# The sample tile seventeenth, the weight chunks in ScalarE's queue, and written order tables

**Profile.** The page is one execution under the profiler, slowest core; times in us unless marked ns, Lnnn a source line. Parts: engine busy times, 40 slices in busy tenths (PEclk is TensorE's granted clock), DMA queues, the critical chain, the costliest instruction groups (busy, mean ns, idle before and its releaser), DMA issues.

```text
span 947.2 us, 33893 instructions; the slowest of 8 cores (937.2 to 947.2 us)
## 1 busy us (share of the span) xinstructions
PE 876.2 (92%) x12992; PEld 622.0 (66%) x12992; DVE 647.8 (68%) x1263; ACT 588.5 (62%) x1175; POOL 243.5 (26%) x435
## 2 busy tenths in 40 slices
PE   2878999999999999999999999999999999998974
PEld 1766756676676677777776677777777766675631
DVE  3477677667677677777777767777777767677732
ACT  3665667566676666666666676666666666665532
...
GB/s 271 308 325 263 185 106 128 121 119 127 105 139 105 139 121 130 122 127 119 132 133 133 126 149 106 124 128 115 118 133 127 120 158 131 144 77 145 134 96 78
DMA packets 271151, 134.22 MB, mean 142 GB/s; under 512 B 249360, under 2 KB 257808, under 8 KB 267792
## 3 DMA queue, kind: packets, MB, share of 16 engines
...
...
## 4 chain that ended last, share of the span: by engine, by line
PE 72%; DMA 13%; DVE 5%; issue 3%; ACT 3%; POOL 1%; SPq 1%; DVEq 0%; ACTq 0%; POOLq 0%
PE bk L597 28%; PE bk L693 10%; PE bk L592 10%; DMA PT<-Pe 6%; PE bk L680 6%; PE bk L683 6%; PE scores L632 4%; PE pv L660 3%; PE bk L703 2%; DMA late<-late 2%; PE scores L640 2%; DMA VC<-wa 2%; DMA xr<-xa 1%; ACT Pe L818 1%; DVE nm L990 1%
## 5 line engine op out<-in xcount | busy, mean ns | idle before, releaser
L597 PE MATMUL bk<-xsT,Win 128*128 128x128 bf16 x6336 | 382.7, 220 | 8.9 <-DVE Win L894 5.5
L597 PEld LDWEIGHTS bk<-xsT,Win 128*128 128x128 bf16 x6336 | 361.7, 98 | 20.3 <-issue 10.5
L818 ACT ACTIVATE Pe<-scores,nm 128x640 bf16<-128x640 f32 (+4 forms) x264 | 199.0, 757 | 126.8 <-DVE nm L990 116.7
L990 DVE TENSOR_REDUCE nm<-scores 128x1 f32<-128x640 f32 (+4 forms) x264 | 196.5, 775 | 37.1 <-PE scores L640 35.6
L693 PE MATMUL bk<-Wg,late 128*128 128x512 bf16 x528 | 127.2, 384 | 6.5 <-DMA late<-late 5.9
L592 PE MATMUL bk<-Win,xsT 128*128 128x512 bf16 x528 | 125.3, 383 | 0.4 <-DVE u L947 0.2
L1133 POOL TENSOR_TENSOR xr<-xr,gt 128x512 f32<-128x512 f32 x66 | 83.8, 1270 | 82.1 <-DVE gt L1034 80.7
L1099 POOL TENSOR_TENSOR st<-st,cst 128x1 f32<-128x1 f32 x99 | 21.2, 214 | 270.9 <-ACT late L824 125.5
L1034 DVE SCALAR_TENSOR_TENSOR gt<-gt,bk 128x512 f32<-128x512 f32 x66 | 44.9, 682 | 65.2 <-ACT gt L835 63.4
L693 PEld LDWEIGHTS bk<-Wg,late 128*128 128x128 bf16 x528 | 49.6, 99 | 60.6 <-issue 11.9
L1022 DVE SCALAR_TENSOR_TENSOR xr<-bk,st,xr 128x512 f32<-128x512 f32 x66 | 49.4, 748 | 52.2 <-PE bk L683 52.2
(11 more groups left out here) (122 smaller groups left out, 1080.0 us busy)
## 6 DMA issues: line engine op xcount, KB each, us to landing
...
VC<-wa SPq DMA_DIRECT2D x5, 1024.0 KB, 14.3
...
PT<-Pe SPq DMA_TRANSPOSE x132, 3.8
```

What stands on the lines that cost most here:

```text
L597: i = T_.matmul(bank[:, 128 * j:128 * j + 128], lhsT=Win[:, d, f:f + 128], rhs=X[:, d, :], start=(d == 0), stop=(d == 7), skip_group_check ...
L818: S_.activation(out=Pe[:, j % 2, lo // 128:5, e, :], in_=scores_ps[:, e, lo:640].rearrange("p (b k) -> p b k", k=128), func=AF.Exp, bias=n ...
L990: V_.tensor_reduce(out=nm[:, n % 2, h:h + 1], in_=scores_ps[:, e, keys_from(n):640], axis=mybir.AxisListType.X, op=ALU.max, negate=True).t ...
```

**Starting point.**

| what | before |
|---|---|
| timed executions, us | 953.27, 953.75, 955.64 |
| median, us | 953.75 |
| span of the profiled execution (core 7, the slowest), us | 947.2 |
| spans of the eight cores, us | 937.2 to 947.2 |
| TensorE busy, us (share of the span) | 876.2 (92%) |
| VectorE, ScalarE, GpSimd busy | 68%, 62%, 26% |
| TensorE busy in 0 to 30 us, warm-up products included | 10.1 of 30 |
| TensorE busy in 40 to 60 us | 14.1 of 20 |
| TensorE busy in 80 to 100 us | 15.9 of 20 |
| TensorE busy in 500 to 700 us | 200.0 of 200 |
| TensorE busy in 900 to 910 us | 3.7 of 10 |
| DMA moved | 134.2 MB, 300 GB/s and more from 10 to 80 us, 122 to 132 GB/s in the middle |

**Computes.**

```python
xn = rmsnorm(x, norm_in)
h, bg, cg, zc, q, k, v, za = project_in(xn, w_in)
u = cg * h
yc = bg * short_conv(u_ext, conv_w, S) * jax.nn.silu(zc)
...
ya = band_attention(qc, k_band, v_band, rel, valid, rel_bias).reshape(B, S, D_ATT)
ya = ya * jax.nn.silu(za)
...
x = x + merge_out(yc, ya, norm_conv, norm_att, w_out)
x = per_layer_embed(x, p, ple_norm, w_ple_gate, w_ple_proj)
```

**Change tried.** The sample tile becomes number 16 of 0 to 32 (the host puts its rows there and takes them out again). The ring of keys and values is indexed by an ordinal that skips it, so tile 17 goes on from tile 15; the masks in the score banks are set for the sample tile and set back after it; the convolution history is carried around it. The 25 weight chunks are issued by ScalarE, between its other units. `make_plan` and its tables of due times are gone; in their place stand written orders for all five engines. Two waits between consecutive tiles are added, on `rf` and on `fin`. The arithmetic of a tile is the same.

```diff
-SAMPLE = 32
+SAMPLE = 16
...
-PERIOD = 25.63
-
-LOOK = {"PE": 0.0, "ACT": 0.0, "DVE": 0.0, "POOL": 0.23, "SP": 0.6}
-EARLY = {"PE": 58.11, "ACT": 35.04, "DVE": 60.0, "POOL": 41.17, "SP": 41.03}
...
-LOADER = "SP"
+LOADER = "ACT"
...
+KEPT = [SAMPLE, NT - 4, NT - 3, NT - 2, NT - 1]
+
+
+def ordinal(n):
+
+    return n - 1 if n > SAMPLE else n
...
+def earlier_reader(n):
+
+    if n == SAMPLE + 1:
+        return SAMPLE
+    if ordinal(n) < RING:
+        return None
+    return n - 3 if n == SAMPLE + 2 else n - 2
...
-ORDERS, START, END, TURNS, EV_USES = make_plan()
...
+def order(text):
+
+    out = []
+    for word in text.split():
+        what, at = word.split("_")
+        n, _, j = at.partition(".")
+        if what[0] == "P":
+            out.append(("P", int(n), what[1]))
         else:
+            out.append((what, int(n), int(j or 0)))
+    return out
...
+PE_ORDER = order("""
+    X_0 X_1 X_2 X_3 Pq_0 Pq_1 Pq_2 Pk_0 S_0 Pq_3 S_0.1 Pk_1 S_0.2 Pv_0 S_0.3 Pk_2 V_0 V_0.1 S_1 Pv_1 Ph_0 V_0.2 Ph_1 S_1.1 V_0.3 Pv_2 Pc_0 S_1.2 Pc_1 S_1.3 Ph_2 Pa_0 Pa_1 Pc_2 Pk_3 V_1 S_2 V_1.1
...
+ACT_ORDER = order("""
+    sqx_0 sqx_1 scx_0 L_0 scx_1 L_1 sqx_2 L_2 sqx_3 scx_2 L_3 scx_3 L_4 W_1 W_3 W_5 W_7 W_9 W_11 L_5 q_0 L_6 W_13 W_15 q_1 L_7 L_8 q_2 k_0 W_17 W_19 e_0 e_0.1 L_9 W_21 e_0.2 q_3 e_0.3 W_23 e_0.4
+    e_0.5 L_10 W_25 k_1 W_27 e_0.6 e_0.7 W_29 L_11 W_31 W_33 k_2 W_35 e_1 e_1.1 L_12 W_37 W_39 h_0 e_1.2 L_13 e_1.3 h_1 W_41 L_14 e_1.4 e_1.5 W_43 W_45 W_47 L_15 a_0 h_2 L_16 e_1.6 W_49 e_1.7 a_1
...
+POOL_ORDER = order("""
...
+    rx_19 gx_15 cv_0.2 hist_18 cv_0.3 cv_2.3 cv_3.3 gx_15.1 rf_15 rr_16 rm_16 rr_17 rx_20 gx_16 hist_19 pT_17 gx_16.1 rf_16 rm_17 rr_18 gx_17 pT_18 hist_20 rx_21 gx_17.1 pT_19 rm_18 rf_17 rr_19
...
+SP_ORDER = order("""
+    x_0 x_1 x_2 rel_0 x_3 TQ_0 TQ_0.1 TQ_0.2 TQ_0.3 TQ_1 TQ_1.1 TQ_1.2 TQ_1.3 TQ_2 x_4 Ty_0 TQ_2.1 Tx_4 TQ_2.2 TQ_2.3 Ty_1 TQ_3 TQ_3.1 Tm_0 gain_0 Ty_2 TQ_3.2 TQ_3.3 Tm_1 TQ_4 ystore_0 TQ_4.1 x_5
...
+                if n in (0, SAMPLE, SAMPLE + 1):
+                    PE.wait_ge(s_mask, {0: 1, SAMPLE: 2, SAMPLE + 1: 3}[n])
...
+            def mask_prompt_again():
+
+                DVE.wait_ge(s_exp, 8 * SAMPLE + 8)
+                mask()
...
+                if earlier_reader(n) is not None:
+                    ACT.wait_ge(s_S, 4 * earlier_reader(n) + 4)
...
+                ACT.wait_ge(s_rf, n - 1)
...
+                elif n == SAMPLE:
+                    prompt = u[:, (SAMPLE + 1) % 2]
+                    G_.tensor_copy(out=prompt[:, :, 0:2], in_=prompt[:, :, 128:130]).then_inc(s_hist, 1)
+                    streams = u[:, SAMPLE % 2].rearrange("p j (s t) -> p j s t", t=34)
...
+                    POOL.wait_ge(s_fin, n - 1)
...
+        first = 128 * SAMPLE
+        m["xa"] = np.concatenate([x_prompt[c, :first], x_sample[own].reshape(128, 1024), x_prompt[c, first:]], axis=0)
```

More of the change, by code:

```diff
@@ L94 @@
-AFTER = {"x": 2.0, "L": 3.6, "Tx": 0.87, "TQ": 0.85, "Ty": 0.87, "Tm": 1.3, "ystore": 1.1, "pT": 3.0}
-LATER = 1.2
-ENGINE = {}
[L97 to L100, removed]
-READ_BY = {"q": "q", "k": "k", "v": "v", "a": "sa", "h": "h", "c": "u", "b": "b", "z": "sz", "st": "rd", "wo": "m1", "g": "t", "p": "gm"}
+LOADER = "ACT"
@@ L105, in keeps @@
+WARM = 16
+KEPT = [SAMPLE, NT - 4, NT - 3, NT - 2, NT - 1]
+def ordinal(n):
+    return n - 1 if n > SAMPLE else n
 def keeps(n):
-    return n >= NT - 5
+    return n in KEPT
 def kv_index(n):
-    return n - (NT - 5)
+    return KEPT.index(n)
+def earlier_reader(n):
[4 more added lines that the diff above has]
+    return n - 3 if n == SAMPLE + 2 else n - 2
 def tenant(c):
     return max((b for b in range(c) if PLACE[b] == PLACE[c]), default=None)
-def takes(u):
-    what, n, j = u
-    t = TAKES.get(what, 0.5)
-    if what == "W":
-        return {"DVE": 0.39, "ACT": 0.61}[CAST_BY[n]] if n < 64 else {"DVE": 0.66, "ACT": 1.04}[CAST_BY[n]]
-    if what == "P" and j in ("v", "a"):
-        return 1.73
-    if n < GROUP and what in ("S", "V", "e", "m", "TQ"):
-        least = {"S": 0.33, "V": 0.0, "e": 0.35, "m": 0.1, "TQ": 0.3}[what]
-        return least + (t - least) * (n + 1) / 5
-    if n == SAMPLE and what in ("S", "V"):
-        return {"S": 0.75, "V": 0.73}[what]
-    return t
@@ L236 @@
-EV = "ev"
-def due(u):
-    what, n, j = u
-    key = what + (str(j) if j else "")
-    if u in ONCE:
-        return ONCE[u]
-    if n in EDGE:
-        return EDGE[n][key]
-    return STEADY[key] + PERIOD * n
-def make_plan():
-    work = follows()
-    engine, index = {u: engine_of(u) for u in work}, {u: i for i, u in enumerate(work)}
-    count, followers, ready = {}, {}, {e: [] for e in ("PE", "ACT", "DVE", "POOL", "SP")}
-    for u, names in work.items():
-        names = [f for f in names if f != EV]
-        count[u] = len(names)
-        for f in names:
-            followers.setdefault(f, []).append(u)
-        if not names:
-            ready[engine[u]].append(u)
-    free = dict(zip(ready, FREE))
-    orders, end, start, turns, uses, dues = {e: [] for e in free}, {}, {}, [], [], {u: due(u) for u in work}
-    rings, coming, left, clock, last = {"SP": [], "ACT": [], "POOL": []}, [], {}, 0.0, None
-    def landed(u, t):
-        end[u] = t
-        for f in followers.get(u, ()):
-            count[f] -= 1
-            if not count[f]:
-                ready[engine[f]].append(f)
-    def transfers(until):
-        nonlocal clock
-        busy = [r for r in rings.values() if r]
-        t = coming[0][0] if coming else 1e9
-        if busy:
-            t = min(t, clock + len(busy) * min(left[r[0]] for r in busy))
-        if t > until or t == 1e9:
-            return False
-        for r in busy:
-            left[r[0]] -= (t - clock) / len(busy)
-        clock = max(clock, t)
-        for r in busy:
-            if left[r[0]] < 1e-6:
-                u = r.pop(0)
-                behind = [x[0] for x in rings.values() if x and x[0][0] in ("x", "L", "ystore")] or [c for c in coming if c[0] < t + 0.5 and c[1][0] in ("x", "L", "ystore")]
-                landed(u, t + AFTER.get(u[0], 1.2) + (LATER if behind and u[0] in ("TQ", "Tx", "Tm", "Ty") else 0.0))
-        while coming and coming[0][0] <= t:
-            _, u = coming.pop(0)
-            left[u] = transfer(u)
-            rings[engine[u]].append(u)
-        return True
-    def at(u):
-        e = engine[u]
-        t = 0.0
-        for f in work[u]:
-            if f != EV and (engine[f] != e or f[0] in TRANSFER):
-                t = max(t, end[f])
-        if u[0] in TURNED and len(turns) >= 3:
-            before = turns[-3]
-            reads = [(READ_BY[before[2] if before[0] == "P" else before[0]], before[1], 0 if before[0] in ("P", "st") else before[2])]
-            if before[0] == "P" and before[2] == "v" and keeps(before[1]):
-                reads.append(("vf", before[1], 0))
-            for r in reads:
-                if r not in end:
-                    return None
-                t = max(t, end[r])
-        if EV in work[u] and len(uses) >= 3:
-            n, k = uses[-3]
-            r = ({"a": "sa", "h": "u", "z": "sz"}[k], n, 0)
-            if r not in end:
-                return None
-            t = max(t, end[r])
-        return max(free[e] + (AFTER_S if e == "PE" and u[0] != "S" and orders["PE"] and orders["PE"][-1][0] == "S" else 0.0), t + RELEASE[e])
-    while sum(map(len, orders.values())) < len(work):
-        best = None
-        for e, units in ready.items():
-            times = [(max(t, dues[u] - EARLY[e]), dues[u], index[u], u) for u in units for t in (at(u),) if t is not None]
-            if times:
-                t0 = min(times)[0]
-                t, _, _, u = min((x for x in times if x[0] <= t0 + LOOK[e]), key=lambda x: x[1:3])
-                if best is None or t < best[0]:
-                    best = (t, e, u)
-        if transfers(best[0] if best else 1e8):
-            continue
-        if best is None:
-            raise RuntimeError("nothing is ready")
-        t, e, u = best
-        ready[e].remove(u)
-        orders[e].append(u)
-        start[u] = t
-        length = takes(u)
-        if e == "PE":
-            length *= next((more for until, more in SLOW if free["PE"] < until), 1.0)
-        free[e] = t + length
-        if u[0] in TRANSFER:
-            coming.append((t + BEFORE.get(u[0], 0.6), u))
-            coming.sort()
-        else:
-            landed(u, free[e])
-        if u[0] in TURNED:
-            turns.append(u)
-        if EV in work[u]:
-            uses.append((u[1], u[0]))
-    while transfers(1e8):
-        pass
-    return orders, start, end, turns, uses
@@ L355 @@
-TURNED = ("P", "st", "wo", "g", "p")
-def engine_of(u):
-    return CAST_BY[u[1]] if u[0] == "W" else {"L": LOADER, "rel": "SP", "gain": "SP"}.get(u[0]) or ENGINE[u[0]]
-def cast_before(n):
-    return [("W", max(i for i in range(n) if CAST_BY[i] == e), 0) for e in ("DVE", "ACT") if e in CAST_BY[:n]]
-ORDERS, START, END, TURNS, EV_USES = make_plan()
```

(83 more changed lines are left out.)

207 lines of the change are left out of this document (85 added, 122 removed), and 17 rows, old and new, of tables (EDGE, TAKES).

**Forecast.** The prediction took TensorE to set the pace in the middle and waits for transfers to cost time at both ends; 953.75 - 6 (transposes) - 2 (x) - 5 (end) + 1 (middle) = 942 us, range 930 to 956 us.

**After the run.** New time over old: 1.0112, so slower.

The change makes the kernel slower: 965.16 us (median of 4 executions, 960.79 to 976.28) against 953.51 us before (4 executions, 952.59 to 955.64). The ratio is 1.0112 (95% interval 1.0079 to 1.0145). An execution in which the cores of one die ran at a lower clock, as here the one of 976.28 us, or which took over 1.5% more than the fastest of its kernel, is left out of every ratio, and in the experiments of the median too.

What follows compares the result with a forecast made beforehand.

Steps and rivals of the forecast that it cites:

- nothing to win in the middle: From 500 to 700 us TensorE is busy 200.0 of 200 us and no arithmetic is removed, so no gain there.
- the two ends: Start and end of the kernel, where TensorE waits for transfers; the time to win was placed there.
- The start: First part of the kernel: chunks in ScalarE's queue save 6 us on transposes and 2 us on x.
- 2 on the load of x: At the start, x no longer shares its first microseconds with weights, since the first chunk starts later: 2 us saved.
- The 6 us on transposes: At the start, two transposes could give back at most 17.2 us outside the chunks' queue; a third, 6 us, was taken.
- The end: End of the kernel: with a prompt tile last, waits for the sample tile's transposes and keys shrink, 5 us saved.
- The middle: Sample tile in the middle, masks set and set back: about 1 us cost, as TensorE can do other tiles' work meanwhile.
- The way to end slower: ScalarE held by chunk issues, written orders losing 1 us in each of some twenty tiles: near 965 us; slower, chance 0.15.
- The sum: Whole kernel: 953.75 - 6 - 2 - 5 + 1 = 942 us.

**Why the prediction was wrong.**

**That there is nothing to win in the middle, and the two ends decide.** The middle had nothing to win, with TensorE busy 200 of 200 us from 500 to 700 us. It had something to lose, and that was put at 1 us.

**The start: 8 us to be won by taking the weight chunks out of SyncE's queue, 6 on transposes and 2 on the load of x.** This is the step that failed. The start lost 9.5 us of TensorE's work in the first 150 us on the slowest core (busy 116.0 before, 106.5 after) and 5 on the median core. The load of x did get faster, 11.13 to 5.83 us, and TensorE's first 30 us gained more than the 2 us forecast: busy 16.3 us against 10.4 on the median core. But the reason given, that no weights move beside it, was not the one. With the orders of before and no chunk issued until 18.25 us that load still took 11.30 us; with the written orders and the chunks back in SyncE's queue TensorE was busy 16.8 us of the first 30. The gain came with the written orders, in which x of the first tile is loaded first and not fourth.

The 6 us on transposes failed outright. In place of two transposes of 13.68 and 11.11 us, the chain of waits now has three of 11.02, 6.94 and 7.38 us in the first 110 us and one of 18.40 us behind them, and the median transpose of the first 150 us went from 4.0 to 6.6 us (to 7.9 us where the orders of before were kept and only the issuer of the chunks changed). Leaving a shared queue did not give them the DMA engines for themselves. The Trainium skill, page "DMA: Bandwidth & Descriptors", section "Issuing engines are not separate DMA queues", states that transfers started by ScalarE, SyncE and GpSimd end up on the same 16 DMA engines and interleave. The trace agrees: 6.6 against 4.0 us. From 30 to 60 us, where two of them take 18 us of the chain, the median core was busy 18.4 us in place of 24.0, which takes back nearly all that the first 30 us had won.

**The main cause of the measured outcome.** It is where the chunk issues stand in ScalarE's in-order list: behind exponentials that wait for transposes. In the changed kernel an exponential waits 7.90 us for a transpose, and only then, at 47.0 us, is the next chunk issued; the transfers, at 322 and 301 GB/s from 40 to 50 and from 50 to 60 us before, fall to 228 and 188. Two runs show it. With GpSimd issuing the chunks and nothing else changed the kernel took 954.7 us, 1.0027 of before (0.9992 to 1.0062) where the change has 1.0112. With ScalarE still the issuer, but the chunk issues, and the casts they wait for, moved ahead of those exponentials in its list, it took 957.0 us, 1.0023 (0.9976 to 1.0071). Each gives back some 8 of the 11 us. The changed kernel was not timed beside these two; set against a near copy of it that was, the one with half of the cache loads cut short, they give back 6 to 9 us. In both the transfers from 40 to 60 us are back at 283 and 297 GB/s on the median core (before 296, changed 200), and TensorE's work comes back where it can use the earlier weights: 35.6 us of the stretch from 60 to 100 us in both, against 33.3 in the changed kernel and 35.5 before.

And with the orders of before untouched except that ScalarE issues the chunks, the kernel took 971.37 us (1.0180): TensorE was busy 97.2 us of the first 150 in place of 116.0, while the middle stayed at 160.0 of 160. That run by itself does not part late chunks from slow transposes.

The slow transposes are a second effect: they were still there in the two runs at 1.0027 and 1.0023 (median 5.6 and 6.5 us), which end level with before all the same. They are not the 8 us. What they cost is more likely the stretch from 30 to 60 us, which neither run gave back (18.5 and 18.4 us busy) and where two of them lie on the chain in the run with GpSimd too, with 12.34 and 7.62 us; no run tests it. The two added waits between tiles were not tried alone; they stand in both of these runs as well, and so have no part in the 8 us.

**The end: 5 us to be won.** Right in kind, and undersized. TensorE's idle time from 860 us to the end went from 23.9 to 15.8 us (-8.1); its 6.5 us of waits for the sample tile's transposes fell to 0.2 for all transposes of exponentials, and the 2.7 us for the keys are gone.

**The middle: 1 us for the sample tile and its masks.** Mis-sized. On the median core TensorE was busy 153.0 us of the 160 around the sample tile, where before it was busy all 160: 7 us, which eats the gain of the end. The two kernels that issue the chunks sooner are busy 152.0 us there, which is why they end level with before and not below it. Cutting the second half of the sample tile's cache loads to 1/32 gave back 1.6 of the 7. With the sample tile moved in the orders of before, by hand, the loss there was 15 us. So the forecast that TensorE has other work to do meanwhile was wrong in both orders. The other middle stretches of the written orders lose little: 1.4 us from 150 to 400 and nothing from 560 to 860 us on the median core. Which units around the sample tile lose the remaining 5 us was not isolated; the waits of the slowest core there are many and short, the longest 1.6 us.

**The way to end slower.** It named ScalarE held by its own issues, and written orders that lose 1 us in each of some twenty tiles, at 965 us, and gave a slower kernel 15%. The number was met by luck; the mechanism was turned round. ScalarE was not held by its issues, which took 0.33 to 0.61 us each (SyncE's before took 0.33 to 2.49 us; the 3.02 us that was read as one was two): the issues were held by ScalarE. And the written orders did not leak 1 us per tile, as the stretches away from the sample tile show. The forecast counted what the transposes would gain by leaving the queue and did not ask what the chunks would stand behind in their new one.

**The sum.** 953.5 + 9.5 (start) + 8.5 (150 to 860 us, of which 6.0 around the sample tile) - 8.1 (end) + 2.2 (more busy time) is 965.6 us, against 965.16 measured and 942 forecast. The terms are differences of two profiled executions, each 4 to 5 us under the median of its kernel, so the sum explains the difference and not the level. By terms the forecast was off by 17.5 us at the start (-8 said, +9.5 found), by 7.5 in the middle (+1, +8.5), by 3.1 the other way at the end (-5, -8.1), and by the 2.2 of busy time that it left out.
